# One level of Strassen in the first two passes of each down-projection

**Trace summary.** The page is one execution under the profiler, slowest core; times in us unless marked ns, Lnnn a source line. Parts: engine busy times, 40 slices in busy tenths (PEclk is TensorE's granted clock), DMA queues, the critical chain, the costliest instruction groups (busy, mean ns, idle before and its releaser), DMA issues.

```text
span 5271.5 us, 95934 instructions; the slowest of 8 cores (5234.6 to 5271.5 us)
## 1 busy us (share of the span) xinstructions
PE 5021.6 (95%) x34586; PEld 3377.3 (64%) x34586; DVE 2740.8 (52%) x3741; ACT 1775.2 (34%) x3362; POOL 2183.5 (41%) x1981
## 2 busy tenths in 40 slices
PE   6999999799999999999999999979999999999998
PEld 3666666566666666666667677746666666666655
DVE  4655636777777777010124243577777777701112
ACT  2233321355555555000013223135555555500000
POOL 0055533667677777111100201156767767611111
PEclk9999999999999999999999999989999999999999
DMA  6256467698977766746553646559883322475898
GB/s 173 40 85 101 73 196 245 163 118 121 115 109 105 109 107 125 251 165 225 199 182 125 216 159 208 174 149 119 122 112 65 67 63 65 118 252 197 273 289 275
DMA packets 197811, 798.04 MB, mean 151 GB/s; under 512 B 20448, under 2 KB 73952, under 8 KB 149984
## 3 DMA queue, kind: packets, MB, share of 16 engines
q0 software_dynamic: 20704, 202.76, 27.5%
q1 hardware_dynamic: 134304, 303.86, 18.7%
q10 hardware_dynamic: 42336, 285.28, 16.4%
HBM read 854.19 MB, written 218.65 MB: 204 GB/s over the span
## 4 chain that ended last, share of the span: by engine, by line
PE 71%; DMA 9%; DVE 8%; POOL 5%; issue 4%; ACT 2%; DVEq 0%; SPq 0%; POOLq 0%; ACTq 0%; another core or an unknown queue 0%
PE ps L109 49%; PE ps L1377 21%; POOL X L1198 3%; DMA xb<-xs 3%; DVE Tg L1153 2%; DMA wA<-f_up 2%; DMA xw<-xa 1%; DVE h L912 1%; ACT s L1081 1%; POOL s L1198 1%; DMA mq<-mo 1%; DVE wA L974 1%; DMA xs<-xb 1%; DVE ps L1146 1%; DMA wo<-wo 1%
## 5 line engine op out<-in xcount | busy, mean ns | idle before, releaser
L109 PE MATMUL ps<-h,wA 128*128 128x344 bf16 x17808 | 2645.3, 311 | 107.7 <-ACT s L1081 66.4
L109 PEld LDWEIGHTS ps<-h,wA 128*128 128x128 bf16 x17808 | 1740.0, 98 | 1012.3 <-issue 156.6
L1377 PE MATMUL ps<-mB,wD 128*128 128x342 bf16 x8448 | 1239.4, 310 | 26.1 <-DMA wD<-wdn 16.7
L1377 PEld LDWEIGHTS ps<-mB,wD 128*128 128x128 bf16 x8448 | 829.2, 98 | 435.3 <-issue 31.1
L160 POOL TENSOR_TENSOR acc<-acc,sq 128x684 f32<-128x684 f32 (+4 forms) x182 | 283.1, 1556 | 1638.8 <-ACT sq L149 1638.8
L974 DVE TENSOR_TENSOR wA<-wA 128x1024 bf16<-128x1024 bf16 x530 | 575.6, 1117 | 74.7 <-DMA wA<-f_up 50.3
L1198 POOL TENSOR_TENSOR X<-X,c 128x344 f32<-128x344 f32 x528 | 558.3, 1057 | 85.3 <-ACT c L1081 12.2
L149 ACT ACTIVATE sq<-xb 128x684 f32<-128x684 f32 (+4 forms) x180 | 134.9, 749 | 1354.5 <-DVE xb L1432 861.1
L1432 DVE TENSOR_TENSOR xb<-xb,ps 128x684 f32<-128x684 f32 x80 | 69.2, 865 | 877.8 <-PE ps L1377 696.3
L1153 DVE SCALAR_TENSOR_TENSOR Ta<-ps,cst,Ta 128x684 f32<-128x684 f32 x528 | 478.6, 927 | 54.2 <-ACT Ta L1093 19.2
L1153 DVE SCALAR_TENSOR_TENSOR Tg<-ps,cst,Tg 128x684 f32<-128x684 f32 x528 | 478.3, 926 | 36.6 <-ACT Tg L1093 4.2
(11 more groups left out here) (101 smaller groups left out, 3477.6 us busy)
## 6 DMA issues: line engine op xcount, KB each, us to landing
wD<-wdn ACTq DMA_DIRECT2D x112, 1408.0 KB, 9.2
wA<-f_up POOLq DMA_DIRECT2D x84, 1024.0 KB, 10.7
wb<-wb ACTq DMA_DIRECT2D x72, 1024.0 KB, 5.2
mq<-mo SPq DMA_DIRECT2D x132, 342.0 KB, 8.2
wdn<-f_dn POOLq DMA_DIRECT2D x32, 1408.0 KB, 25.3
mB<-mq SPq DMA_DIRECT2D x24, 1197.0 KB, 14.7
xb<-xs SPq DMA_DIRECT2D x64, 342.0 KB, 8.9
xl<-xs SPq DMA_DIRECT2D x56, 343.0 KB, 6.0
```

The source lines that it names most:

```text
L109: ins = e.do.matmul(out, l, r, start=(start and i == 0), stop=(i == len(pairs) - 1), skip_group_check=not start)
L1377: ins = e.do.matmul(k.bank(b, 0, NN), w[:, j * 128:(j + 1) * 128], down_row(k, p, j, c0, c0 + NN), start=(i == 0), stop=(i == NFC - 1))
```

**Old kernel.**

| | before |
|---|---|
| time, median of 3 runs | 5308.86 us (5305.09 to 6107.44) |
| the profiled execution: its own time, span of the slowest core | 5273.01 us, 5271.5 us |
| TensorE matmuls, busy | 34586, 5021.6 us (95% of the span) |
| VectorE, GpSimd, ScalarE busy | 52%, 41%, 34% of the span |
| matmuls of the down-projections | 8448, 1239.4 us busy, idle before them 26.1 us |
| of that idle time: for weights, for rows | 16.7 us, 8.1 us |
| mean granted TensorE clock, dies 0 and 1 | 0.986, 0.985 |

**Reference program.**

```
D_MODEL, D_FF, RMS_EPS = 2048, 5632, 1e-5

def conv_ffn(h, w_up, conv_w, conv_b, w_down):
    up = jnp.einsum('bsd,df->bsf', h, w_up)                # (B,S,2*D_FF)
    up = causal_dwconv3(up, conv_w) + conv_b               # three taps over positions
    g, a = jnp.split(up, 2, axis=-1)
    return jnp.einsum('bsf,fd->bsd', jax.nn.silu(g) * a, w_down)

for i in range(2):
    h = rmsnorm(x, mixer_norm[i])
    x = x + (short_conv_mixer, spatial_gating_mixer)[i](h, ...)
    h = rmsnorm(x, f_norm[i])
    x = x + conv_ffn(h, f_up[i], f_conv_w[i], f_conv_b[i], f_down[i])
return rmsnorm(x, final_norm)
```

**Change tried.** In the first two passes of each layer a step takes two output chunks, c and c+8, two halves of the 44 row chunks, and two windows. These are the 2 x 2 blocks of weights (`b0`, `b21`, `b12`, `b1`, each 2816 columns) and of rows (0 to 3, each 22 x 342 = 7524 columns). Seven products of 22 matmuls replace eight. VectorE makes five weight sums for each of the 16 steps and five row sums for each pass (`H_SUMS`: 4 = 0+3, 6 = 0+2, 5 = 1+3, 2 = 2-3, 1 = 1-0). ScalarE copies five products out of PSUM, GpSimd combines them into the residual in six additions per step. The first weight sum, the first row sum and the second weight sum of a layer stand ahead of the up-projection's last taps on VectorE. The third pass is as before, but with the weights in halves and the rows in four blocks. The buffers are laid out anew; the diff is cut to the places of the sums, the loads and the products.

```diff
@@ -1107,6 +1107,9 @@
             e.wait_ge(*k.at("acc", ("ab"[l], 2), 15))
         e.wait_ge(*k.at("up", l, n, 1))
         copy(n, "s4", 1)
+        if n == len(k.sets) - 1:
+            for x in ("b0", "b21", "b1"):
+                down_half(k, e, l, 0, x)
         if n:
             tap(n - 1, 1)
         e.wait_ge(*k.at("up", l, n, 2))
...
@@ -1132,10 +1135,9 @@
         e.wait_ge(*k.at("up", l, n, 6))
         copy(n, "c12", 2)
         tap(n, 0)
-        if n == len(k.sets) - 3:
-            down_weights(k, e, l, 0)
     n = len(k.sets) - 1
     tap(n, 1)
+    down_half(k, e, l, 0, "b12")
     silu(n, 0)
     silu(n, 1)
...
@@ -1187,6 +1189,7 @@
     e.wait_ge(*k.at("comb", l, n, 3))
     e.wait_ge(*k.at("up", l, n, 7))
     into(n, 3, "X")
+    sd_first_sums(k, e, l)
     taps(n, 0)
     taps(n, 1)
...
+HB = 15072
+WH = 5632
+
+H_PLACE = [{0: 0, 1: 1, 2: 2, 3: 3, 4: 4, 6: 5, 5: 6}, {3: 7, 0: 3, 2: 4, 1: 5, 4: 2, 6: 0, 5: 6}]
+H_LAST = {0: 1, 1: 0, 2: 2, 3: 4}
+SD_ORDER = [("f4", 3, 1), ("f2", 4, 0), ("b1", 6, 2), ("b21", 2, 0), ("f5", 0, 2), ("b0", 5, 1), ("b12", 1, 3)]
+SD_SUMS = [("f4", "b21", "b0", ALU.subtract), ("f2", "b0", "b1", ALU.add), ("b21", "b21", "b1", ALU.add), ("f5", "b12", "b1", ALU.subtract), ("b12", "b12", "b0", ALU.add)]
+SD_RAW = {"b0": (0, 0), "b21": (0, 1), "b12": (1, 0), "b1": (1, 1)}
...
+    r = {"b0": 4, "b21": 3, "f4": 0, "f2": 5, "b1": 8, "b12": 9, "f5": 2, "idle": (6, 7, 1)}
+    k.sd_places = [r]
+    for s in range(15):
+        r = {"b0": r["idle"][0], "b21": r["idle"][1], "f4": r["idle"][2], "b1": r["f4"], "b12": r["f2"], "f2": r["b1"], "f5": r["b21"],
+             "idle": (r["f5"], r["b0"], r["b12"])}
+        k.sd_places.append(r)
+    free = [(a, (14, 7)) for a in r["idle"]] + [(r[x], (15, 7 if x == "b0" else i + 1)) for i, (x, hb, b) in enumerate(SD_ORDER)]
+    free = [f for f in free if f[0] < 8]
+    k.down_slots = [free[2 * i:2 * i + 2] for i in range(4)]
...
+def down_rows(k, e, l, T, blk, rows=None, piece=0):
+
+    half, w = divmod(blk, 2)
+    place = H_PLACE[T][blk] if T < 2 else H_LAST[blk]
+    for i in range(NQ)[rows] if rows else range(NQ):
+        e.wait_ge(*k.at("m", l, k.set_of[11 * half + i % 11, 1, T]))
+    r = rows or slice(0, NQ)
+    out = k.hD[place][:, :].rearrange("p (r c) -> p r c", c=NN)[:, r, :]
+    src = k.mq_d[T][:, NQ * half:NQ * half + NQ, w * NN:(w + 1) * NN][:, r, :]
+    e.do.dma_start(out=out, in_=src).then_inc(*k.land(f"hb{place}{piece}", "hb", l, T, blk, piece))
...
+def down_half(k, e, l, s, x):
+
+    last = len(k.sets) - 1
+    jj, half = SD_RAW[x]
+    c = s % 8 + 8 * jj
+    a = k.sd_places[s][x]
+    e.wait_ge(*k.at("wdn16", l, c))
+    if s == 0:
+        e.wait_ge(*k.at("up", l, last - 1, 7))
+        if x in ("b1", "b12"):
+            e.wait_ge(*k.at("mult", l, last - 3 if x == "b1" else last - 2, 1))
+    elif x in ("b1", "b12"):
+        e.wait_ge(*k.at("sd", l, s - 1, 1 if x == "b1" else 2))
+    elif s == 1:
+        e.wait_ge(*k.at("up", l, last, 7))
+    else:
+        e.wait_ge(*k.at("sd", l, s - 2, 5 if x == "b0" else 6))
+        if x == "b21":
+            e.wait_ge(*k.at("sw", l, s - 2, "b12"))
+    e.do.dma_start(out=k.wH[a][:, :], in_=k.wdn_d[l * NCH + c][:, half * 2816:(half + 1) * 2816]).then_inc(*k.land(f"wH{a}", "wh", l, s, x))
...
+def sd_tensor(k, e, l):
+    for s in range(16):
+        T = s // 8
+        copied = {3: "s1", 4: "s5", 5: "s4"}
+        for i, (x, hb, bank) in enumerate(SD_ORDER):
+            b = 4 * (s % 2) + bank
+            if x in SD_RAW and x not in ("b21", "b12"):
+                e.wait_ge(*k.at("wh", l, s, x))
+            else:
+                e.wait_ge(*k.at("sw", l, s, x))
+            if i in copied:
+                e.wait_ge(*k.at("sd" + copied[i], l, s))
+            else:
+                e.wait_ge(*k.at(*k.empty[b]))
+            order = list(range(NQ))
+            if s == 0 and i == 0:
+                order = [r for r in order if r not in (10, 21)] + [10, 21]
+            for m, r in enumerate(order):
+                if s % 8 == 0:
+                    if hb in (0, 3):
+                        e.wait_ge(*k.at("hb", l, T, hb, 0 if T or hb == 0 else 0 if r < 10 else 2 if r in (10, 21) else 1))
+                    else:
+                        e.wait_ge(*k.at("hs", l, T, hb))
+                ins = e.do.matmul(k.bank(b, 0, NN), k.wH[k.sd_places[s][x]][:, r * 128:(r + 1) * 128], k.hD[H_PLACE[T][hb]][:, r * NN:(r + 1) * NN],
+                                  start=(m == 0 and i not in copied), stop=(m == NQ - 1), skip_group_check=(i in copied))
+            ins.then_inc(*k.mark("products", "sd", l, s, i + 1))
+            if s == 8 and i == 1:
+                tag, wd0, s0 = down_stat(k, l, 0)
+                stat_tensor(k, e, tag, k.down_accb[0], wd0, s0)
+        for b in range(4):
+            k.empty[4 * (s % 2) + b] = ("dadd", l, 2 * s + b // 2)
...
 def down_tensor(k, e, l):
-    first = [j for j in range(NFC) if j not in (32, 43)] + [32, 43]
-    for n in range(down_count(k, l)):
+    sd_tensor(k, e, l)
...
+def sd_scalar(k, e, l):
+    def copy(s, nm, b, place):
+        e.do.activation(out=k.sdS[place][:, :], in_=k.bank(4 * (s % 2) + b, 0, NN), func=AF.Copy).then_inc(*k.mark("scalar", "sd" + nm, l, s))
+
+    for s in range(16):
+        if s < 15:
+            down_half(k, e, l, s + 1, "b0")
+            down_half(k, e, l, s + 1, "b21")
+        else:
+            down_weights(k, e, l, 32)
+        if s == 0:
+            e.wait_ge(*k.at("intoD", l, len(k.sets) - 1))
+        else:
+            e.wait_ge(*k.at("sdx", l, s - 1, 3))
+        e.wait_ge(*k.at("sd", l, s, 1))
+        copy(s, "s4", 1, 0)
+        if s < 15:
+            down_half(k, e, l, s + 1, "b1")
+        if s:
+            down_square(k, e, l, 2 * s - 2)
...
+            down_square(k, e, l, 2 * s - 1)
+            e.wait_ge(*k.at("sdx", l, s - 1, 5))
+        e.wait_ge(*k.at("sd", l, s, 3))
+        copy(s, "s5", 2, 2)
+        if s == 8:
+            stat_scalar(k, e, *down_stat(k, l, 0))
+        if s == 15:
+            down_weights(k, e, l, 33)
+        e.wait_ge(*k.at("sdx", l, s, 1))
+        e.wait_ge(*k.at("sd", l, s, 5))
+        copy(s, "c12", 2, 2)
+        if s == 15:
+            down_weights(k, e, l, 34)
+        e.wait_ge(*k.at("sdx", l, s, 4))
+        e.wait_ge(*k.at("sd", l, s, 6))
+        copy(s, "c21", 1, 1)
+    down_weights(k, e, l, 35)
+    down_square(k, e, l, 30)
+    down_square(k, e, l, 31)
...
+def sd_wsum(k, e, l, s, i):
+
+    last = len(k.sets) - 1
+    o, a, b, op = SD_SUMS[i]
+    w = k.sd_places[s]
+    for x in (a, b):
+        e.wait_ge(*k.at("wh", l, s, x))
+    if i == 4:
+        e.wait_ge(*k.at("sw", l, s, "f5"))
+    elif i == 2:
+        e.wait_ge(*k.at("sw", l, s, "f4"))
+    if s == 0:
+        if i == 1:
+            e.wait_ge(*k.at("up", l, last, 7))
+        elif i == 3:
+            e.wait_ge(*k.at("mult", l, last, 1))
+    elif i == 0:
+        if s == 1:
+            e.wait_ge(*k.at("mult", l, last, 1))
+        else:
+            e.wait_ge(*k.at("sd", l, s - 2, 7))
+    elif i == 1:
+        e.wait_ge(*k.at("sd", l, s - 1, 3))
+    elif i == 3:
+        e.wait_ge(*k.at("sd", l, s - 1, 4))
+    e.do.tensor_tensor(out=k.wH[w[o]][:, :], in0=k.wH[w[a]][:, :], in1=k.wH[w[b]][:, :], op=op).then_inc(*k.mark("vector", "sw", l, s, o))
+
+
+def sd_hsum(k, e, l, T, i):
+
+    last = len(k.sets) - 1
+    o, a, b, op = H_SUMS[i]
+    place = H_PLACE[T]
+    if o == 2:
+        e.wait_ge(*k.at("hs", l, T, 6))
+    elif o == 1:
+        e.wait_ge(*k.at("hs", l, T, 5))
+    elif T:
+        e.wait_ge(*k.at("sd", l, 7, {4: 4, 6: 5, 5: 6}[o]))
+    else:
+        e.wait_ge(*k.at("up", l, last - 2 if o == 4 else last, 7))
+    parts = [slice(0, 22)] if T or o == 1 else [slice(0, 10), slice(11, 21), slice(10, 22, 11)]
+    for piece, r in enumerate(parts):
+        for x in (a, b):
+            e.wait_ge(*k.at("hb", l, T, x, piece if x in down_pieces_of(T) else 0))
+        v = [k.hD[place[x]][:, :].rearrange("p (r c) -> p r c", c=NN)[:, r, :] for x in (o, a, b)]
+        e.do.tensor_tensor(out=v[0], in0=v[1], in1=v[2], op=op).then_inc(*k.mark("vector", "hs", l, T, o))
+
+
+def sd_first_sums(k, e, l):
+
+    sd_wsum(k, e, l, 0, 0)
+    sd_hsum(k, e, l, 0, 0)
+    sd_wsum(k, e, l, 0, 1)
...
+def sd_vector(k, e, l):
+    last = len(k.sets) - 1
     work = iter(())
     if l == 1:
-        e.wait_ge(*k.at("up", l, len(k.sets) - 1, 7))
-        for i in range(3):
-            e.do.memset(k.xd[i][:, 0:2], 0.0).then_inc(*k.mark("vector", "xzero", i))
-    for n in range(down_count(k, l)):
+        e.wait_ge(*k.at("mult", l, last, 1))
+        for i in range(4):
+            e.do.memset(k.xs4[i][:, 0:2], 0.0).then_inc(*k.mark("vector", "xzero", i))
+    sd_hsum(k, e, l, 0, 1)
+    for i, x in ((2, 3), (3, 2), (4, 4)):
+        sd_wsum(k, e, l, 0, i)
+        sd_hsum(k, e, l, 0, x)
+    for s in range(16):
+        if s < 15:
+            for i in range(5):
```

(156 more changed lines are left out.)

137 lines of the change are left out of this document (94 added, 43 removed).

**Forecast.** The prediction took TensorE to bound the down-projections: 102 us saved there, about 100 us lost at the starts of passes in both layers, perhaps some 10 us for late weights. It gave 5318 us, range 5265 to 5385.

**Effect.** The edit cost 1.1% of the run time.

The changed kernel takes 5363.91 us (median of 4 runs, from 5361.47), and its ratio to the kernel before is 1.0106, with a 95% interval of 1.0076 to 1.0135: about 56 us slower, although 704 products are gone. A ratio compares only runs in which no die's clock had been lowered, as it is in some runs of either kernel, and none is given where too few such runs are left.

What follows compares the result with a forecast made beforehand.

Steps and rivals of the forecast that it cites:

- 704 fewer products at 0.1451 us, 102 us less: Down-projections: 7 x 22 products per Strassen step instead of 8 x 22 save 102 us, if VectorE keeps up.
- Sums of 2.9 and 7.5 us: VectorE in the Strassen passes: 2.9 us per weight sum, 7.5 us per row sum, estimated at 0.98 ns a column.
- large sums at twice the rate: Strongest way to a faster kernel: VectorE's large sums run twice as fast by column, starts lose half, about 5255 us.
- A first step of about 60 us because VectorE makes the sums one after another: First pass's start: sums follow the last up-projection product, so the step ends after some 60 us instead of 22.
- A second pass that starts with about 40 us instead of 22: Between the passes: row sums wait for places the last step frees, 18 to 20 us more.
- Late weights at the change to the last pass, some 10 us: Change to the last pass: weights that arrive late may add some 10 us.

**Why the prediction was wrong.**

The change was forecast to take 9 us more (5318 against 5308.86) and took about 56 us more.

**The main cause.** The loss lies in the third pass, whose products the change leaves as they were: 22.5 us in layer 0 and 35.7 in layer 1, 58 us together, while the two Strassen passes cost 0.6 us more than before in both layers. At the end of each Strassen pass three of the next pass's four row blocks are loaded into places that the last step frees one after the other; they arrive late, and TensorE stands and then runs at a lower clock (0.78 and 0.73 granted across the two boundaries of core 7, 1.00 in the steady steps). With these three blocks cut to one of 22 rows at both boundaries, every wait kept, the kernel ran at 0.9991 (0.9961 to 1.0020) of the kernel before instead of 1.0106 (1.0076 to 1.0135): the slowdown was gone. The kernel before had room for a whole next pass and loaded it twelve chunks ahead.

Much of the lateness comes from how a block is read: cut by window, in runs of 684 bytes. With the gate products stored so that a block lies in one run for each partition, the three blocks loaded at the end of the first pass had landed 26 us after the first was issued instead of 34, and the boundaries (the second pass's first step and the third pass's first 88 products) took 112.9 us in both layers instead of 149.0, where one row of 22 had brought them to 105.4. That kernel took 5832 us as a whole, because its split stores went with late weights in the up-projection, so only these stages of it are compared.

The prediction, step by step:

- *704 fewer products at 0.1451 us, 102 us less.* This held but for little: the seven steady steps of a pass took 158.9 and 158.3 us, where 1078 products at that distance make 156.4. Most of the rest goes with VectorE's sums: cut to 1/22, they left 156.9 and 156.8.
- *Sums of 2.9 and 7.5 us.* Too high: 1.97 and 4.31 us were measured. The slope had been taken from mean times of sums of 344 and 1024 columns, some of which run beside a busy GpSimd: those of 1024 took from 675 to 2170 ns each in the kernel before. The ones with GpSimd idle took 332 and 686 ns (medians of core 5), 0.52 ns a column more; that gives 1.62 and 4.07 us, and the large sums took 1.62 and 4.08 us where nothing held them up. The mechanism that was named as the way to a faster kernel, large sums at twice the rate, came largely true (0.70 and 0.57 ns a column against 0.98), and the time didn't fall, because at the starts VectorE waited for rows (14.9 us ahead of one piece of a row sum).
- *A first step of about 60 us because VectorE makes the sums one after another.* It took 57.0 and 56.8 us, and that the number fits is in part luck: the sums were shorter than forecast, and a wait for rows that was not in the forecast stood in their place. In layer 1 of core 7 TensorE waits 13.9 us for the last two rows, and with the sums cut to 1/22 the step still took 49.2 and 46.5 us. Putting the taps ahead of the first three sums took about 4 us a layer off it; filling the last two rows from rows stored long before took as much, since all row blocks still came late.
- *A second pass that starts with about 40 us instead of 22.* It took 40.4 and 42.7, and the reason given (row sums that wait for freed places) is right, but about half of what lies above 22 us is the loads into those places: with one row of 22 it took 31.3 and 31.2. So for the first two passes a forecast of 2 us less stood against a measured 0.6 us more in both layers.
- *Late weights at the change to the last pass, some 10 us.* This is the step that failed: the third pass lost 22.5 and 35.7 us, 58 us in both layers, and the rows were late, not the weights: of the 52.9 us that TensorE idled ahead of its products on core 7, 31.5 ended with rows, 21.4 with VectorE's additions to the residual and none with weights. Its first 88 products took 33 us instead of 12.8; in layer 1, where the rest of the pass runs at a DMA share above 0.9 before and after, that rest fell from 238.4 to 220.1 us when the boundary's rows were left out. The term was put at 10 us although the diff has three of the third pass's four row loads wait for products of the last Strassen step. With 58 us in place of 10 the forecast's own sum gives 5365 us.

With rows and sums both cut, 91 us of the changed kernel's stage time went, and the first step was still 49 us against 22. That run's traces show where most of the rest lies: its first 22 products were through only 27 us after the up-projection's last product (mean over both layers of eight cores), 21 us of which TensorE stood idle, most of them for row loads; the other 132 products then took 22 us. A store that keeps long runs on both sides was not tried.

**What to carry to other kernels.**

A scheme that saves products but fills the buffer for the next stage with its own sums moves the next stage's loads to the boundary: count their bytes, the length of their runs, and when the first place comes free, as a term of its own, also in stages whose arithmetic is unchanged. Take the price of a large operation from executions of the same operation with the engine beside it idle, and add what its company costs as a term of its own; a slope through means mixes the two. And when an in-order engine's queue is rearranged, look at what may stall behind the moved instruction: here the taps stood for rows that they did not need.

**What the runs showed of the hardware.**

VectorE's sums and GpSimd's additions hold each other up. VectorE's sums of 2816 columns took 1.62 us with GpSimd idle and 2.14 us beside a busy GpSimd (medians of core 7). GpSimd's additions of 342 columns, in the changed kernel (core 7) and with VectorE's sums cut to 1/22 (core 2), duration in ns min/median/max:

```profile
L1685 POOL TENSOR_TENSOR xb<-xb,sS x160: 780/1686/2245, 2194.1 to 5069.8; 128x342 f32<-128x342 f32 x160
L1685 POOL TENSOR_TENSOR sS<-sS,sS x32: 900/1804/18062, 2176.7 to 5060.0; 128x342 f32<-128x342 f32 x32
```

```profile
L1686 POOL TENSOR_TENSOR xb<-xb,sS x160: 780/791/1463, 2164.4 to 5030.5; 128x342 f32<-128x342 f32 x160
L1686 POOL TENSOR_TENSOR sS<-sS,sS x32: 906/909/979, 2160.1 to 5020.9; 128x342 f32<-128x342 f32 x32
```

One addition lasted 18.06 us while VectorE made ten sums without a pause. The Trainium skill, in "GPSIMD Engine Reference", 1. Specifications, says that GpSimd's SBUF interfaces are shared with VectorE, with contention when a VectorE instruction has two SBUF inputs; these rows agree.

The issuing engine itself was held by loads of many short runs: the three loads of 1881 KB at the end of the first pass took SyncE 17.5 us to issue in runs of 684 bytes and 1.8 us in runs of 15048 (means of eight cores and both layers). The Trainium skill, in "DMA: Bandwidth & Descriptors", Why small descriptors are slow (HBM only), puts a fixed cost of about 3 cycles on each packet; as an estimate from that page, 684 bytes are 22 beats of 32 bytes, so about 3/22 = 14% more. From the first issue to the last landing the three loads took 30% more (34.0 against 26.2 us), and the measurement decides.

Stores were hurt more than loads were helped: with each of the gate products' stores split into two, in runs of 684 bytes instead of 1368, the kernel took 5832 us or more, and VectorE's wait for the up-projection's weights rose from 85.9 to 437.3 us. Which part of that split delays the weights is not shown.
